# Two weight slabs' low parts at each change of stage move from VectorE to GpSimd

### What is the reference?

```python
def ffn_sublayer(x, g, shift, scale, gate, w_in, w_out):
    return x + FFN_RES * gate * swiglu(modulate(rms_norm(x, g), shift, scale), w_in, w_out)
...
    for i in range(DEPTH):          # DEPTH = 2; x: 256 latent tokens, h: 256 context tokens, D = 1024
        ...
        x = ffn_sublayer(x, g_norm[i, 0], mx[0], mx[1], mx[2], ffn_w_in[i, 0], ffn_w_out[i, 0])
        h = ffn_sublayer(h, g_norm[i, 0], mc[0], mc[1], mc[2], ffn_w_in[i, 0], ffn_w_out[i, 0])
        xm = modulate(rms_norm(x, g_norm[i, 1]), mx[3], mx[4])
        hm = modulate(rms_norm(h, g_norm[i, 1]), mc[3], mc[4])
        if i % 2 == 0:
            ox, oh = ab_mixer(xm, hm, ...)      # windowed attention beside a convolution module
        else:
            ox, oh = mla_mixer(xm, hm, ...)     # latent attention
        x = x + mx[5] * ox
        x = ffn_sublayer(x, g_norm[i, 2], mx[6], mx[7], mx[8], ffn_w_in[i, 1], ffn_w_out[i, 1])
        if not last:
            h = h + mc[5] * oh
            h = ffn_sublayer(h, g_norm[i, 2], mc[6], mc[7], mc[8], ffn_w_in[i, 1], ffn_w_out[i, 1])
    return rms_norm(x, g_final)
```

### What does the change do?

GpSimd gets a helper, `stage_low`, called for the first two slabs of four stages. It waits until the low parts before them are done and, for each slab, until its high part is there, and then subtracts in four pieces of 128 x 512; the last piece counts `lo_ready` up. The memsets and GpSimd's other subtractions keep their place behind it. VectorE's two subtractions in `both_tail` go; its order is otherwise the same.

```diff
--- before.py
+++ after.py
@@ -476,11 +476,24 @@
                         pool.wait_ge(tap_add, n)
                     pool.tensor_tensor(conv[:, c], conv[:, c], tap_slot(n), ALU.add).then_inc(tap_add, 1)
 
-            pool.wait_ge(lo_ready, W_AB + 2)
+            def stage_low(w0):
+
+                pool.wait_ge(lo_ready, w0)
+                for w in (w0, w0 + 1):
+                    pool.wait_ge(hi_ready, w + 1)
+                    for n in range(4):
+                        c = slice(n * 512, (n + 1) * 512)
+                        last = pool.tensor_tensor(w_lo[:, w % 2, c], raw[:, w % 2, c], w_hi[:, w % 2, c].bitcast(F32),
+                                                  ALU.subtract)
+                    last.then_inc(lo_ready, 1)
+
+            stage_low(W_AB)
             for c in range(7):
                 split_lo(W_AB + 2 + c, (W_AB + c) % 2)
                 add_taps(ADDS_AFTER[c], ADDS_AFTER[c + 1])
             add_taps(ADDS_AFTER[7], CONV_ADDS)
+            for w0 in (W_FFN1, W_FFN2, W_MLA):
+                stage_low(w0)
             pool.wait_ge(lo_ready, W_MLA + 2)
             pool.memset(kr_even_hi[HIGH].bitcast(F32), 0.0).then_inc(kr_zeros, 1)
             pool.wait_ge(kr_zeros, 1)
@@ -916,8 +929,6 @@
                     add_square(name, 8 + t, sq[:, t, half(1)], ss[:, 0, half(1)])
                 for t in range(2):
                     add_square(name, 10 + t, ss[:, 1, half(t)], ss[:, 0, half(1)])
-                split_lo(w + 4, w % 2)
-                split_lo(w + 5, (w + 1) % 2)
                 rsqrt(CALL[name] + 1, ps[HALF_BANK[1]][:, 0:2], 2, 1.0 / D, NORM_EPS)
                 scale_tiles(name, 1, CALL[name] + 1, ps[HALF_BANK[1]][:, 0:LAT])
                 low_tiles(name, 1)
```

### What does the profiler show before the change?

The page is one execution under the profiler, slowest core; times in us unless marked ns, Lnnn a source line. Parts: engine busy times, 40 slices in busy tenths (PEclk is TensorE's granted clock), DMA queues, the critical chain, the costliest instruction groups (busy, mean ns, idle before and its releaser), DMA issues.

```text
span 1789.4 us, 24339 instructions
## 1 busy us (share of the span) xinstructions
PE 1674.4 (94%) x9022; PEld 1442.6 (81%) x9022; DVE 1176.0 (66%) x2002; ACT 615.7 (34%) x833; POOL 125.6 (7%) x71
## 2 busy tenths in 40 slices
PE   5999999999958899999999999999999879989996
PEld 4788888888846698888888888888888867889996
DVE  5777777778787768777777763653334865555455
ACT  3321221234456542222212342222123445444433
POOL 0000000003745000000000000000000122000000
PEclk9999999999957999999999999999999979989999
DMA  7754544532200015545445323322222211134543
GB/s 278 275 199 178 199 188 176 202 127 95 84 34 1 1 48 218 203 183 206 188 176 199 130 95 137 144 94 95 102 105 97 95 53 66 53 129 172 188 168 115
DMA packets 45717, 245.91 MB, mean 137 GB/s; under 512 B 5200, under 2 KB 6352, under 8 KB 25424
## 3 DMA queue, kind: packets, MB, share of 16 engines
q1 hardware_dynamic: 45648, 244.98, 37.1%
HBM read 243.92 MB, written 1.05 MB: 137 GB/s over the span
## 4 chain that ended last, share of the span: by engine, by line
PE 81%; DVE 12%; ACT 3%; issue 3%; POOL 0%; DMA 0%; ACTq 0%; DVEq 0%; SPq 0%; POOLq 0%
PE ps L1420 14%; PE ps L1422 14%; PE ps L1429 14%; PE ps L1268 10%; PE ps L1270 10%; PE ps L1269 10%; PE ps L1294 3%; PE ps L1458 2%; PE ps L1492 2%; ACT w_hi L569 1%; DVE w_lo L963 1%; PE ps L1534 1%; DVE rt L834 1%; DVE work L866 1%; DVE ps L1074 1%
## 5 line engine op out<-in xcount | busy, mean ns | idle before, releaser
L963 DVE TENSOR_TENSOR w_lo<-raw,w_hi 128x2048 fp32r<-128x2048 f32 x144 | 329.7, 2292 | 318.9 <-ACT w_hi L569 279.2
L1420 PE MATMUL ps<-a_hi,w_hi 128*128 128x512 f32 (+1 forms) x1280 | 454.1, 365 | 9.5 <-DVE work L983 9.5
L1422 PE MATMUL ps<-a_lo,w_hi 128*128 128x512 f32 (+1 forms) x1280 | 453.3, 364 | 0.0
L569 ACT ACTIVATE w_hi<-raw 128x2048 fp32r<-128x2048 f32 x88 | 168.6, 1916 | 361.5 <-PE ps L1429 349.1
L1420 PEld LDWEIGHTS ps<-a_hi,w_hi 128*128 128x128 f32 x1280 | 243.3, 190 | 48.5 <-DVE work L983 8.0
L1268 PE MATMUL ps<-h_hi,w_lo 128*128 128x512 f32 (+1 forms) x776 | 269.6, 347 | 7.6 <-DVE h_lo L990 6.4
L1422 PEld LDWEIGHTS ps<-a_lo,w_hi 128*128 128x128 f32 x1280 | 243.3, 190 | 37.5
L1429 PE MATMUL ps<-a_hi,w_lo 128*128 128x512 f32 (+1 forms) x1280 | 269.0, 362 | 0.0
L1270 PE MATMUL ps<-h_hi,w_hi 128*128 128x512 f32 (+1 forms) x776 | 267.9, 345 | 0.0
L1269 PE MATMUL ps<-h_lo,w_hi 128*128 128x512 f32 (+1 forms) x776 | 267.9, 345 | 0.0
L1429 PEld LDWEIGHTS ps<-a_hi,w_lo 128*128 128x128 f32 x1280 | 220.1, 189 | 37.4
(11 more groups left out here) (216 smaller groups left out, 2015.0 us busy)
## 6 DMA issues: line engine op xcount, KB each, us to landing
raw<-wstream SPq DMA_DIRECT2D x157, 1024.0 KB, 4.9
mring<-wmod SPq DMA_DIRECT2D x144, 512.0 KB, 3.6
xT<-tokens SPq DMA_DIRECT2D x4, 512.0 KB, 6.0
cb<-cond SPq DMA_DIRECT2D x1, 1024.0 KB, 6.5
out<-spare SPq DMA_DIRECT2D x8, 128.0 KB, 1.9
cst<-consts SPq DMA_DIRECT2D x1, 449.0 KB, 7.4
vec<-vecs SPq DMA_DIRECT2D x1, 174.0 KB, 7.6
ccol<-cond_cols SPq DMA_DIRECT2D x1, 8.0 KB, 1.6
```

Of the source, the lines that this page charges most:

```text
L569: act.activation(w_hi[:, (w + j) % 2], raw[:, (w + j) % 2], ACT.Copy).then_inc(hi_ready, 1)
L963: dve.tensor_tensor(w_lo[:, slot], raw[:, slot], w_hi[:, slot].bitcast(F32), ALU.subtract).then_inc(lo_ready, 1)
L1420: pe.matmul(bank, hi, a_hi[:, k, 0:nt], start=k == 0, stop=False, skip_group_check=True)
L1422: pe.matmul(bank, hi, a_lo[:, k, 0:nt], start=False, stop=False, skip_group_check=True)
```

### What were the times without the change?

| | |
|---|---|
| median of 3 runs | 1785.64 us (1782.25 to 1791.33) |
| profiled execution, span | 1789.4 us |
| TensorE busy | 1674.4 us, 94% |
| VectorE busy | 1176.0 us, 66% |
| ScalarE busy | 615.7 us, 34% |
| GpSimd busy | 125.6 us, 7%, in 71 instructions |
| DMA queue of the loads | 37.1% of 16 engines |

### What was expected?

TensorE, busy 94% of the span, was taken to bound the kernel. Removing about 1.4 us of root wait at each of four changes gave 5.6 us less than before, 1780 us, with a range of 1774 to 1787.

### What happened to the run time?

New time over old: 1.0129, so slower.

The changed kernel took 1811.2 us (1810.27 to 1812.15, 4 runs) against 1788.49 us of the kernel before in the same sessions: a ratio of 1.0129 with a 95% interval of 1.0103 to 1.0154, so it is 22.7 us slower. The prediction was 1780 us, with a range of 1774 to 1787.

A forecast was written before the change was run, and what follows sets the result against it.

The forecast's parts named there:

- The gain: At four changes of stage: the root no longer waits behind VectorE's two subtractions (4.49 us), about 1.4 us each, 5.6 us.
- GpSimd's low parts come before TensorE wants them: First change of stage: second slab's low part is there by 414.8; TensorE wants the first at 415.15, second after 417.2.
- GpSimd's work runs beside VectorE's scaling of the latent half: At a change of stage: this scaling has about 1.5 us of slack by estimate, so GpSimd's work doesn't reach the path.
- 1.28 were reckoned: GpSimd's subtraction of a slab: 4.59 us whole, perhaps 4 x 1.28 = 5.1 us in pieces.
- The way to the other side: GpSimd and VectorE slow each other streaming SBUF; low parts or latent tiles 3 us late at each change, 1792 us.
- all slower outcomes together: Whole kernel: slower by over 0.5%, chance 0.06.

### Why was the prediction wrong?

The change moved two weight slabs' subtractions at each of four changes of stage from VectorE to GpSimd. It made the kernel 22.7 us slower (1811.2 against 1788.49 us) because GpSimd's pieces now run beside VectorE instructions that read two operands from SBUF, and each of those then takes about as long as one whole piece. The eight low tiles of the latent half, for which TensorE waits, grew from 3.26 to 9.90 us at the first change.

- *The gain: the 1/sqrt of the context half need no longer wait behind 4.49 us of subtractions, worth 1.4 us at each of four changes, 5.6 us in all.* The mechanism was right, the count was not, and that the sum fits is partly luck. With zeros written in place of the subtraction, so that nothing collides, the kernel took 1782.25 against 1788.74 us, a ratio of 0.9967 (0.9952 to 0.9981), 5.9 us (3.4 to 8.6). But only three of the four changes had this wait in the kernel before (1.3, 1.3 and 1.6 us, 4.3 together); at the second TensorE was busy throughout. What the other 1.6 us are, if they are more than the spread of the runs, stays open.
- *GpSimd's low parts come before TensorE wants them.* Right: in the changed kernel no wait for them stands at a change of stage. They stayed early even though most pieces beside the tiles took 1.44 us, where 1.28 were reckoned.
- *GpSimd's work runs beside VectorE's scaling of the latent half, which has 1.5 us of slack, and nothing of it reaches the path.* This step failed. The tiles were taken at their old duration of 0.48 us each, and only the slack was weighed; beside GpSimd's pieces they took 1.48 us each, so the eight took 6.6 us longer at the first change. TensorE waits 13.8 us for them over the four changes, which with 3.4 us of gone waits for the root makes 10.4 us of idle time.
- *The clock was not in the sum.* While TensorE starves, its granted clock falls to 0.50, which is 1.2 GHz, at the first change from about 412 to 419 us, and sweeps of 2.08 us take 3.21. TensorE's busy time for the same 9022 matmuls grew by 10.5 us. Idle and busy growth together are the 21 us by which the profiled span grew. By an estimate from the granted clock of one-microsecond slices, the lower level cost about 10 us of busy time at the four changes, where the kernel before had none of it. But stretches at the lower level shifted elsewhere too (right behind the first change, from 436 to 440 us, the kernel before stood at 0.57; the changed one stood at 1.00 from 438 to 450 us). That the slower clock at the changes is the whole of the busy growth is therefore not shown.
- *The way to the other side: both engines slow each other while they stream SBUF, 3 us at each change, 1792 us.* The right place, but all slower outcomes together had a chance of 6%, the size was too small by more than half, and the mechanism was too loose. That both engines stream SBUF isn't enough. GpSimd reading constant tiles that nobody depends on cost 26.6 us; GpSimd writing for as long in the same places cost nothing (ratio 1.0001). With sixteen pieces a slab instead of four the eight tiles took 4.79 us and the kernel 1791.48 us (1787.19 before); with one piece, two of eight tiles took 3.10 and 4.72 us, the rest 0.47, and the kernel 1806.93. So a hold lasts until the GpSimd instruction ends, whatever its length. Against the run that writes zeros, the collision costs 22.7 + 5.9 = 28.6 us, 7 us a change.

What misled was the choice of rows, for the kernel before already shows the collision. Its rotary products read two SBUF operands (`sq<-sq,cst`), and the first of them runs beside one of GpSimd's slabs (timeline of VectorE, then of GpSimd):

```profile
473.79 3.29 DVE L1024 TENSOR_TENSOR sq<-sq,cst 128x256 f32<-128x256 f32 x1
...
491.49 0.42 DVE L1024 TENSOR_TENSOR sq<-sq,cst 128x256 f32<-128x256 f32 x1
```

```profile
472.18 4.61 POOL L463 TENSOR_TENSOR w_lo<-raw,w_hi 128x2048 fp32r<-128x2048 f32 x1 [0.69 <-ACT w_hi L499]
```

The product is held to 477.08, 0.29 us behind the end of GpSimd's instruction at 476.79; alone it takes 0.42 us. The median of its group of ten hides this, its maximum does not (424/426/3285 ns). The instructions that run beside GpSimd most of the time there, the convolution taps, take 746 to 756 ns throughout; they read one operand from SBUF and one from PSUM. The Trainium skill, SBUF — State Buffer, section "Who interferes with whom", has the rule that was missed: two SBUF inputs on VectorE contend with a GpSimd instruction that reads SBUF. The runs agree, with 1813.79 us for reading and 1787.38 us for writing, where the kernel before took 1787.19.

Holding GpSimd back until the eight tiles were done gave 1798.93 us (1788.74 before). The tiles were whole again (3.26 us), but GpSimd then ran beside the additions of squares, 0.95 us a pair before and 2.45 and 2.71 now, and beside the root, where a pair of 128 x 1 steps went from 0.35 to 2.44 us. The tiles, the additions and most steps of the root read two SBUF operands, so neither start of GpSimd that was tried got clear of them. A start behind the root, beside the scaling of the context half, which reads PSUM, was not tried.

### What carries over to other kernels?

Before work goes to GpSimd, list the VectorE instructions that will run beside it: mark those with two operands in SBUF, reckon each at the length of one GpSimd instruction at least (1.48 us beside pieces of 1.44, 0.60 beside 0.47), and ask whether the critical path runs through them; VectorE instructions with one operand in SBUF and one in PSUM, and GpSimd work that only writes, were free here; one multiplication from SBUF to SBUF was not (below). In a trace where the two already overlap, read the maximum of each VectorE group beside its median. If the move is still wanted, cut GpSimd's work finely (sixteen pieces cost 0.26% where four cost 1.29%), and fear most for chains of tiny VectorE steps. And an engine's busy time that grows after work was taken off it can be the sign of such a hold, for the wait is shown as the instruction's own duration.

### What did the runs show of the hardware?

- A VectorE instruction with two SBUF operands waits for the GpSimd instruction in progress: 0.48 us became 1.48 us beside pieces of 128 x 512, 0.60 us beside 128 x 128, and up to 4.72 us beside 128 x 2048. Beside pieces of 128 x 512 one VectorE instruction gets its turn for each piece, and GpSimd's pieces grow too, from 1.30 us for the first to a median of 1.44.
- A short VectorE instruction is held as well: two steps on 128 x 1 took 2.44 us instead of 0.35 beside pieces of 128 x 512.
- One SBUF operand is not always safe: in the kernel before, a multiplication of a constant tile by a column, from SBUF to SBUF, took 4.59 us instead of 0.29 beside a GpSimd slab that began with it (4.50 us). A multiplication by a column that writes PSUM (`ps<-ypad,vec`, 128 x 512) was not held: two of them took 0.81 and 0.74 us within the 9.11 us of two other slabs. The root's integer step on 128 x 2 (`ri<-rv`), an instruction of the same name without a column, took 0.20 us beside GpSimd. What tells these apart was not tried. The same section of the Trainium skill (SBUF — State Buffer, "Who interferes with whom") says that a VectorE instruction in a 2-port performance mode contends too; no run here shows in which mode any of them ran.

```profile
509.49 4.59 DVE L1117 TENSOR_SCALAR rdiag<-cst,rinv 128x128 f32<-128x128 f32 x1
```

```profile
509.49 4.50 POOL L463 TENSOR_TENSOR w_lo<-raw,w_hi 128x2048 fp32r<-128x2048 f32 x1 [3.40 <-ACT w_hi L499]
```

- TensorE's granted clock fell from 1.00 to 0.50 at the first change, where it was never kept waiting for more than 0.91 us at once; the waits came by turns, with matmuls in between.
